# Order of the splits in the heads of the first and last feed-forward of a two-layer trunk

## What was changed

In the first and last feed-forward (`ffn in (0, 3)`) the heads on ScalarE and VectorE are put in another order. The split of unit n + 6 goes ahead of the split of the differences of x on both engines, and that of n + 7 ahead of the second half of them. On VectorE the split of n + 8 stands before `sum_1`, `sum_3` and `up_of(2)`, and `up_of(3)` before `sum_4`. In all four feed-forwards the high part of the last activations (`high(3)`) moves behind the copy of form 0's bank, and `up_of` gets a further wait. No operation is added or left out.

```diff
--- before.py
+++ after.py
@@ -1408,25 +1408,43 @@
                     act.wait_ge(a_ready, f + u + 1)
                     copy(tile_of(turn_hi, u), work[:, u % 2, :]).then_inc(act_hi_ready, 1)
 
-                if ffn == 3:
-                    silu(0)
-                x_forms_high(ffn, 0)
-                x_forms_high(ffn, 1)
-                if ffn < 3:
+                if ffn in (0, 3):
+                    if ffn == 3:
+                        silu(0)
+                    x_forms_high(ffn, 0)
+                    if ffn == 0:
+                        silu(0)
+                    else:
+                        split(n + 6)
+                    x_forms_high(ffn, 1)
+                    if ffn == 0:
+                        split(n + 5)
+                        split(n + 6)
+                    high(0)
+                    silu(1)
+                    split(n + 7)
+                    high(1)
+                else:
+                    x_forms_high(ffn, 0)
+                    x_forms_high(ffn, 1)
                     split(n + 5)
                     silu(0)
-                high(0)
-                split(n + 6)
-                silu(1)
-                high(1)
-                split(n + 7)
+                    high(0)
+                    split(n + 6)
+                    silu(1)
+                    high(1)
+                    split(n + 7)
                 silu(2)
                 split(n + 8)
                 high(2)
                 split(n + 9)
                 silu(3)
                 split(n + 10)
-                high(3)
+
+            def last_high(ffn):
+
+                act.wait_ge(a_ready, 4 * ffn + 4)
+                copy(tile_of(turn_hi, 3), work[:, 1, :]).then_inc(act_hi_ready, 1)
 
             def pair_of_silu(q):
 
@@ -1454,6 +1472,8 @@
                 else:
                     act.wait_ge(pair_product, q)
                 snapshot(ffn, s, 0, pair_gu[:, :, 0, H:T])
+                if s == FIRST:
+                    last_high(ffn)
                 split(n + 3)
                 split(n + 4)
                 snapshot(ffn, s, 2, pair_gu[:, :, 0, 0:H])
@@ -1874,6 +1894,8 @@
 
                 def up_of(u):
                     dve.wait_ge(unit_done, n + 2 * u + 2)
+                    if u:
+                        dve.wait_ge(a_ready, f + u)
                     tt(work2[:, :], ps_s[:, 2 + u % 2, :], rstd[:, :], ALU.mult).then_inc(up_scaled, 1)
 
                 def product_of(u):
@@ -1924,28 +1946,52 @@
                 if ffn == 0:
                     positions()
                     angles()
-                x_forms_low(ffn, 0)
-                low_of(0)
-                gate_of(1)
-                up_of(1)
-                split(n + 6)
-                product_of(1)
-                x_forms_low(ffn, 1)
-                low_of(1)
-                split(n + 7)
-                gate_of(2)
-                sum_1(ffn, FIRST)
-                sum_3(ffn, FIRST)
-                up_of(2)
-                split(n + 8)
-                product_of(2)
-                sum_2(ffn, FIRST)
-                low_of(2)
-                gate_of(3)
-                split(n + 9)
-                sum_4(ffn, FIRST)
-                up_of(3)
-                split(n + 10)
+                if ffn in (0, 3):
+                    split(n + 6)
+                    gate_of(1)
+                    x_forms_low(ffn, 0)
+                    up_of(1)
+                    low_of(0)
+                    product_of(1)
+                    split(n + 7)
+                    low_of(1)
+                    x_forms_low(ffn, 1)
+                    gate_of(2)
+                    split(n + 8)
+                    sum_1(ffn, FIRST)
+                    sum_3(ffn, FIRST)
+                    up_of(2)
+                    product_of(2)
+                    sum_2(ffn, FIRST)
+                    low_of(2)
+                    gate_of(3)
+                    split(n + 9)
+                    up_of(3)
+                    sum_4(ffn, FIRST)
+                    split(n + 10)
+                else:
+                    x_forms_low(ffn, 0)
+                    low_of(0)
+                    gate_of(1)
+                    up_of(1)
+                    split(n + 6)
+                    product_of(1)
+                    x_forms_low(ffn, 1)
+                    low_of(1)
+                    split(n + 7)
+                    gate_of(2)
+                    sum_1(ffn, FIRST)
+                    sum_3(ffn, FIRST)
+                    up_of(2)
+                    split(n + 8)
+                    product_of(2)
+                    sum_2(ffn, FIRST)
+                    low_of(2)
+                    gate_of(3)
+                    split(n + 9)
+                    sum_4(ffn, FIRST)
+                    up_of(3)
+                    split(n + 10)
                 product_of(3)
                 low_of(3)
 
```

## What the kernel has to compute

```python
def rms_norm(x, g):
    y = x * lax.rsqrt(jnp.mean(x * x, axis=-1, keepdims=True) + EPS)
    return y * g

def swiglu(h, wg, wu, wd):                 # wg, wu: 1024 x 2816, wd: 2816 x 1024
    return (jax.nn.silu(h @ wg) * (h @ wu)) @ wd

for layer in range(2):
    x = x + 0.5 * swiglu(rms_norm(x, ffn_norm[layer, 0]), ...)
    x = x + (hybrid_mixer if layer == 0 else pool_mixer)(rms_norm(x, ...))
    x = x + 0.5 * swiglu(rms_norm(x, ffn_norm[layer, 1]), ...)
```

## The kernel as it stood

| | before |
| --- | --- |
| time, median of 3 runs (lowest to highest) | 1689.89 us (1689.74 to 1690.93) |
| profiled execution: its time, its span | 1690.82 us, 1689.0 us |
| TensorE busy | 1674.9 us (99%) |
| VectorE busy | 1285.5 us (76%) |
| ScalarE busy | 753.4 us (45%) |
| granted TensorE clock, mean | 1.0 |
| VectorE busy from 39 to 66 us / from 1352 to 1387 us | 25.20 of 27 us / 33.34 of 35 us |
| first feed-forward, first matmul of unit n + 6 | 48.20 us |
| form 0, form 1, form 2 (units n + 8, n + 9, n + 10) | 59.21, 62.08, 66.18 us |
| last feed-forward, the same four | 1367.49; 1378.49, 1381.36, 1385.47 us |

### Profiler output for the unedited kernel

How to read it: one execution, slowest core, us unless ns; L and a number is a source line. 1 busy time by engine, 2 the same in 40 slices (tenths; PEclk the granted TensorE clock), 3 DMA queues, 4 the chain that set the end, 5 groups by cost and what they waited for, 6 DMA issues and landing times.

```text
span 1689.0 us, 25810 instructions
## 1 busy us (share of the span) xinstructions
PE 1674.9 (99%) x10644; PEld 1492.2 (88%) x10644; DVE 1285.5 (76%) x1466; ACT 753.4 (45%) x1008; POOL 121.2 (7%) x115
## 2 busy tenths in 40 slices
PE   8999999999999999999999999999999999999999
PEld 7899999987876688999999889999998889999997
DVE  6977877767788658887877687877876798778774
ACT  7434435443237555444434464434434644344341
POOL 0010300032014220000000200000001000000000
PEclk9999999999999999999999999999999999999999
DMA  7422422162420034332421443422411334224212
GB/s 219 141 85 76 150 76 87 63 149 71 102 66 26 14 100 138 112 113 75 131 95 38 126 125 101 138 87 76 150 38 65 106 117 147 79 76 149 75 58 68
DMA packets 180924, 165.05 MB, mean 98 GB/s; under 512 B 15396, under 2 KB 156680, under 8 KB 180808
## 3 DMA queue, kind: packets, MB, share of 16 engines
q1 hardware_dynamic: 179960, 162.79, 30.8%
q10 hardware_dynamic: 848, 0.61, 0.2%
HBM read 160.89 MB, written 2.10 MB: 96 GB/s over the span
## 4 chain that ended last, share of the span: by engine, by line
PE 92%; DVE 5%; issue 1%; ACT 1%; DMA 0%; SPq 0%; DVEq 0%; ACTq 0%
PE ps_s L747 19%; PE ps_s L749 19%; PE ps_s L748 19%; PE ps_y L747 6%; PE ps_y L748 6%; PE ps_y L749 6%; PE ps_stat L747 2%; PE ps_aux L747 2%; PE ps_aux L749 2%; PE ps_stat L749 2%; PE ps_aux L748 2%; PE ps_stat L748 2%; PE ps_s L1153 1%; PE ps_y L1182 1%; PE ps_aux L1202 1%
## 5 line engine op out<-in xcount | busy, mean ns | idle before, releaser
L747 PE MATMUL ps_s<-xg_hi,w_hi 128*128 128x256 f32 (+1 forms) x1280 | 409.7, 320 | 1.3 <-DVE w_lo L1793 1.3
L749 PE MATMUL ps_s<-xg_hi,w_lo 128*128 128x256 f32 (+1 forms) x1280 | 406.6, 318 | 0.0
L748 PE MATMUL ps_s<-xg_lo,w_hi 128*128 128x256 f32 (+1 forms) x1280 | 406.6, 318 | 0.0
L1793 DVE TENSOR_TENSOR w_lo<-raw,w_hi 128x1024 fp32r<-128x1024 f32 (+2 forms) x210 | 252.8, 1204 | 135.9 <-ACT w_hi L1333 135.7
L747 PE MATMUL ps_s<-xt_hi,w_hi 128*128 128x256 f32 x1152 | 326.2, 283 | 2.1 <-ACT pair_gu L1333 2.1
L748 PE MATMUL ps_s<-xt_lo,w_hi 128*128 128x256 f32 x1152 | 326.0, 283 | 0.0
L749 PE MATMUL ps_s<-xt_hi,w_lo 128*128 128x256 f32 x1152 | 326.0, 283 | 0.0
L1333 ACT CAST w_hi<-raw 128x1024 fp32r<-128x1024 f32 (+1 forms) x212 | 217.7, 1029 | 183.6 <-PE ps_s L749 78.3
L747 PEld LDWEIGHTS ps_s<-xg_hi,w_hi 128*128 128x128 f32 x1280 | 243.9, 191 | 21.2 <-issue 3.5
L748 PEld LDWEIGHTS ps_s<-xg_lo,w_hi 128*128 128x128 f32 x1280 | 243.9, 191 | 18.6 <-issue 1.4
L749 PEld LDWEIGHTS ps_s<-xg_hi,w_lo 128*128 128x128 f32 x1280 | 243.8, 190 | 16.5
(11 more groups left out here) (369 smaller groups left out, 2386.3 us busy)
## 6 DMA issues: line engine op xcount, KB each, us to landing
scratch<-in_ffn_w_down SPq DMA_DIRECT2D x64, 512.0 KB, 4.7
raw<-in_ffn_w_gate SPq DMA_DIRECT2D x48, 512.0 KB, 4.0
raw<-in_ffn_w_up SPq DMA_DIRECT2D x48, 512.0 KB, 6.1
raw_b<-in_ffn_w_gate SPq DMA_DIRECT2D x40, 512.0 KB, 4.9
raw_b<-in_ffn_w_up SPq DMA_DIRECT2D x40, 512.0 KB, 6.9
raw<-in_hyb_w_in SPq DMA_DIRECT2D x18, 512.0 KB, 3.8
raw<-in_ffn_w_down SPq DMA_DIRECT2D x8, 768.0 KB, 5.5
raw_b<-in_ffn_w_down SPq DMA_DIRECT2D x8, 768.0 KB, 5.3
```

Source lines behind the costliest of these rows:

```text
L747: mm(bank, hi, x_hi, start=first, stop=False, **kw)
L748: mm(bank, hi, x_lo, start=False, stop=False, **kw)
L749: return mm(bank, lo, x_hi, start=False, stop=last, **kw)
L1793: tt(shaped(weight(w_lo, n, 0, BLOCKS[n] * P)), source, shaped(f32(weight(w_hi, n, 0, BLOCKS[n] * P))), ALU.subtract).then_inc(lo_ready, 1)
```

## Timing with the edit

Change in run time: +0.17%.

| | before | after |
| --- | --- | --- |
| median (18 runs each, on the same chip) | 1690.83 us | 1693.40 us |
| ratio of the times, 95% interval | | 1.0017, 1.0010 to 1.0025 |
| profiled execution: time, span | 1690.82, 1689.0 us | 1693.67, 1691.9 us |
| head of the first feed-forward | 44.16 us | 45.80 us |
| from its end to the head of the last one | 1273.77 us | 1273.77 us |

A forecast was written before the change was run, and what follows sets the result against it. TensorE, busy 99% of the span, was taken to bound the kernel. The 3.4 us saved is spent by the third form, then the fourth loses 2 x 1.2 = 2.4 us: 1692.3 us, range 1689.8 to 1693.7.

The forecast's parts named there:

- both old waits: TensorE's waits near the heads, for the seventh unit's low part (1.3 us) and the first form's copied bank (2.1 us).
- The wait for the copied bank: TensorE's wait near the heads for the copy of the first form's bank, 2.1 us over both, would be removed.
- the gap and the chain on VectorE: Behind the third gate VectorE waits 1.7 us, until 54.85, for ScalarE's cast; all its later work slides.
- The addition that frees form 3's bank: On VectorE in the first head, formerly at 68.25, it would end at 70.3; TensorE wants it at 69.05.
- TensorE's wait for form 1: New wait of 1.9 us: the second form's low part ends near 63.2, while TensorE wants it at 61.3.
- TensorE's clock: A lower granted clock after new waits of about 2 us was named only for the slower case, about 1694.5 us.
- both savings: The gains from removing TensorE's two waits near the heads, 3.4 us in all, gone by the third form's start at 66.2.
- a time of 1694.5 us: Slower by over 0.2%, chance 0.18: lower clock, or the slide reaching the fifth and sixth forms, another 1 us per head.
- The predicted loss at form 3: At the fourth form TensorE waits 1.2 us in each head for VectorE's addition to free the bank, 2.4 us in all.
- The other theory: Rival in the experiments: parts of x behind the weights, or bank copy ahead of last activations, cost the time; no chance given.

## Review

### Why the prediction had the cause right and a step wrong

Form 0 is the first of the half-size products behind the plain units of a head (unit n + 8), form 1 is unit n + 9, and so on. A head ends here with the first matmul of form 5.

**The main cause.** The changed order puts VectorE's split of form 0's weights directly behind the third gate (`gate_of(2)`), while ScalarE casts those weights only behind the SiLU of that gate. VectorE stands idle for 1.64 us in each head, all its later work slides, TensorE waits 2.35 us in the first head and 2.01 us in the last for the low part of form 1, and its clock falls to half for most of that form. The change took 1693.40 us beside 1690.83. With the split put back behind the up scaling, and nothing else altered, the kernel took 1689.94 us beside 1690.79 for the kernel before; with the cast moved ahead of the SiLU instead, 1690.04 us. Both lie within their uncertainty of the kernel before: the slowdown is gone.

**Right: both old waits go.** The prediction put all that could be won at 3.4 us over both heads, the sum of the idle times shown for TensorE. The wait for the copied bank is gone, and form 0 began 1.11 us sooner in the first head and 0.76 us in the last, counted from the head's start. The idle times removed there were 0.82 and 0.47 us, so 0.3 us more was won at each place than the trace shows as idle; the prediction had counted on 0.8 us in the first head.

**Right: the gap and the chain on VectorE.** VectorE's gap was put at 1.7 us and measured 1.64. The addition that frees form 3's bank was put at 70.3 us, which is 39.55 us from the head's start in the kernel before; it ended at 69.83 us, 39.52 us from the head's start. TensorE's wait for form 1 was put at 1.9 us and measured 2.35 and 2.01; in the first head 0.3 us of the difference is that TensorE came earlier than counted. The Trainium skill (TensorE: Matmul & The Clock Gate, the table at its head) has the queues of ScalarE and VectorE as strictly first in, first out. The trace agrees: the weight sum behind the split needs no cast, and with the split moved away it started 0.60 us after the start of the gate, but in the changed kernel, behind the waiting split, 3.46 us after it.

**Wrong: TensorE's clock, priced at nothing.** The prediction had form 2 start as late as before, both savings spent, and then 1.2 us lost at form 3, which waits until VectorE's addition has freed its bank. It kept the granted clock at full level in its sum and named a lower one only as the way to a time of 1694.5 us, at 1 us in each head, a price for which no row was given (1692.3 and twice 1 us would also be 1694.3). The clock did fall: form 1 took 4.42 us where form 0 takes 2.87 in the kernel before, 1.5 us more. So form 2 started 0.3 us later after form 1 than before, where the prediction had counted on winning 1.1, and from the head's start it came 1.73 us later in the first head and 1.71 us in the last. The wait at form 3 did not appear, because the slow form 1 covered it: the addition ended at 69.83 us, before TensorE was done with form 2.

With nine extra matmuls filling the wait, all else the same, form 1 took 2.97 us at a clock of 1.00, form 2 came only 0.14 and 0.20 us later than in the kernel before, and a wait of 0.87 us stood at form 3 instead. The heads grew by 1.23 and 1.27 us over the kernel before, which is the prediction's 1.2 us. That shows both parts: idle time lowered the clock, and the rest of the account holds when the clock does not fall. The predicted loss at form 3 overlaps the clock's cost, so the clock adds 0.4 us to each head and not the whole 1.5. The Trainium skill (the same page, HAM oscillation — how this bites in real kernels) describes a kernel that waits for DMA, about 3 to 5 us each time: TensorE idles, and the next work is at half rate. The trace here agrees in part: the wait was for VectorE and shorter, 2.01 and 2.35 us, and the work behind it ran at full rate for 1 us before it fell to half.

**The sum.** First head, from the traces: form 0 sooner, -1.11; form 0 to form 1, 5.39 us in place of 2.87, +2.52; form 1 to form 2, 4.42 in place of 4.10, +0.32; form 2 to form 5, 8.64 in place of 8.73, -0.09. Together +1.64 us; the last head gives +1.65. The prediction had +1.2 in each: 3.3 us in the heads where 2.4 was forecast, and 0.8 of the 0.9 us between them went when the wait was filled. The medians differ by 2.6 us; that this is nearer to 2.4 than the heads are is luck, within the spread of the runs. The prediction called a time within 0.2% the likeliest and gave a slowdown of over 0.2% less than one chance in five. The measured ratio is 1.0017, inside 0.2%, but its interval runs from 1.0010 to 1.0025: this is a small slowdown clear of no change. The forecast of 1692.3 us, 2.4 us over the median of 1689.89 that it started from, already pointed to that side; calling it much the same as no change was too weak.

**The other theory fell.** The copied bank ahead of the last activations, tried alone, took 1688.88 us beside 1690.79 and shortened the heads by 0.52 and 0.54 us. The new place of the parts of x and the earlier splits of units n + 6 and n + 7 are in both repaired kernels. With the split of form 0's weights put back, which leaves these and the copy, the heads are another 0.33 and 0.09 us shorter than with the copy alone, so these moves don't lengthen the heads. The medians of the two kernels, 1689.94 and 1688.88 us, stand the other way round; the start of the profiled executions (31.33 and 29.79 us to the first head) differs by more than that, and whether the order has a part in it was not tried.

### What to carry to other kernels

When an operation is moved forward on one engine, check where its input is made on the other: an in-order engine turns an early place for one operation into a stall for all that follows, here 1.64 us of idle time for work that was ready. Price a new wait of TensorE of about 2 us with the clock behind it: here it cost 1.5 us in the work that followed, of which 0.4 us per head was left, as it covered another wait. Look for it in the spacing of the matmuls and the granted clock, as the busy share doesn't show it. When a wait is removed, look for the next one of the same chain: in all four kernels tried, the wait for form 3's bank took back 0.5 to 0.9 us in each head.

### What the runs showed of the hardware that was not expected

- Waits of TensorE of 2.01 and 2.35 us were each followed by the lower clock; waits of 0.47 to 1.07 us in the heads of the kernel before, and of 0.23 to 0.87 us in the heads of the other kernels, were not (granted clock 1.00 in the stretches around them).
- The fall did not come with the wait but behind it: the matmuls started 0.12 us apart from 63.05 to 64.08 us, then 0.21 us apart until about 67.5 us. A look at the first matmuls after a wait would have missed it.
- A shorter wait was followed by the fall too, near the start of the execution. In the kernel with the split put back, TensorE waited 1.41 us for the input until 9.91 us, with smaller pauses behind it; the granted clock was 0.97 from 9 to 12 us, 0.50 from 12 to 15 us and 0.96 from 15 to 18 us. So the waits of 1.07 us and less that did no harm here give no safe length.
- The granted clock can't be trusted in the first microseconds of a trace: in the kernel before it reads 1.00 from 9 to 15 us, yet matmuls of 128x512 start 0.43 us apart from 12.00 to 13.28 us and 0.23 us apart from 14.86 us on.
